# Tile 0 of a conditioned trunk kernel: layer-norm steps two groups sooner, conv banks freed in gate one

## What was changed

In gate one of tile 0 the four conv banks join the common pool at group 4, after the last conv chunk (group 3), where before they joined at group 4 of gate two. In gate two the layer norm's first step moves from group 4 to group 2, its second from 5 to 3, and its first four rows stand at groups 4 to 7 (before: two rows, at 6 and 7). In PO the remaining four rows stand at groups 0 to 3 (before: six, at 0 to 5). Computation, operations and all other stages stay as they are.

```diff
-        stage_G(0, 0, hooks((0, cv(6)), (3, md(SH2, 0)), (3, cv(7)), (7, md(SH2, 1))), chains)
-        stage_G(0, 1, hooks((1, step(lns)), (2, s_pool), (3, step(lns)), (4, lambda: conv_banks(True)), (4, step(lnp)), *[(j, step(mg0)) for j in (2, 3, 4, 5)],
-                            (5, step(lnp)), (6, step(lnp)), (7, step(lnp)), (6, step(mg1)), (7, step(mg1))))
+        stage_G(0, 0, hooks((0, cv(6)), (3, md(SH2, 0)), (3, cv(7)), (4, lambda: conv_banks(True)), (7, md(SH2, 1))), chains)
+        stage_G(0, 1, hooks((1, step(lns)), (2, s_pool), (3, step(lns)), (2, step(lnp)), (3, step(lnp)), *[(j, step(mg0)) for j in (2, 3, 4, 5)],
+                            *[(j, step(lnp)) for j in (4, 5, 6, 7)], (6, step(mg1)), (7, step(mg1))))
         load_x(1)
         n1 = norm1(1)
-        stage_PO(0, hooks(*[(j, step(mg1)) for j in range(2)], *[(j, step(lnp)) for j in range(6)], *[(j, step(n1)) for j in (1, 3, 5, 7)]))
+        stage_PO(0, hooks(*[(j, step(mg1)) for j in range(2)], *[(j, step(lnp)) for j in range(4)], *[(j, step(n1)) for j in (1, 3, 5, 7)]))
```

## What the kernel has to compute

```python
h = _rms(x) * (1.0 + sc1) + sh1                     # sc, sh, g come from silu(c) @ w_ada + b_ada
a_val, a_gate, u, ga, gb = split(h @ w_in)          # five times 1024 columns
a = a_val * sigmoid(a_gate)
conv = depthwise_conv(concat(conv_hist, a), conv_w) + conv_b        # 31 taps, causal
mu  = mean(conv, axis=-1)                           # layer norm over the 1024 channels
var = mean(square(conv - mu), axis=-1)
cn = (conv - mu) * rsqrt(var + EPS) * ln_g + ln_b
o_a = silu(cn) @ w_conv_out
pooled = trailing_means(concat(pool_hist, u), windows=(2, 4, 8, 16)) - u
o_b = (pooled @ pool_mix * pool_scale) @ w_pool_out
m = sigmoid(ga) * o_a + sigmoid(gb) * o_b
x = x + g1 * (m @ w_out)
h2 = _rms(x) * (1.0 + sc2) + sh2
x = x + g2 * (square(relu(h2 @ w_ff1)) @ w_ff2)
y = _rms(x) * final_g
```

## Baseline

| | us |
|---|---|
| median of 3 runs | 1210.86 |
| lowest and highest | 1209.73, 1212.89 |
| the profiled execution's own time | 1214.27 |
| its span on the profiled core (core 4) | 1211.1 |
| spans of the 8 cores | 1198.7 to 1211.1 |
| PE busy in the span | 1091.9 (90%) |
| DVE, ACT, POOL busy | 655.8, 541.7, 463.1 |

### Profiler output for the unedited kernel

The page is one execution under the profiler, slowest core; times in us unless marked ns, Lnnn a source line. Parts: engine busy times, 40 slices in busy tenths (PEclk is TensorE's granted clock), DMA queues, the critical chain, the costliest instruction groups (busy, mean ns, idle before and its releaser), DMA issues.

```text
span 1211.1 us, 24984 instructions; the slowest of 8 cores (1198.7 to 1211.1 us)
## 1 busy us (share of the span) xinstructions
PE 1091.9 (90%) x6354; PEld 515.0 (43%) x6354; DVE 655.8 (54%) x1025; ACT 541.7 (45%) x999; POOL 463.1 (38%) x413
## 2 busy tenths in 40 slices
PE   0599998869999999978999999999999999979995
PEld 0354554434454555433344444434444444424442
DVE  2211224425687776744599687645896886530002
ACT  3236882434456412634546313735464137156401
POOL 5124645164123235837312336664122256420011
PEclk9999997989999999988999999999999999979997
DMA  9999596499999999796889789783898635524422
GB/s 187 200 165 175 80 166 137 106 209 211 150 131 170 176 189 180 194 232 169 177 172 173 156 186 244 227 254 94 171 243 216 198 142 191 184 79 140 162 83 70
DMA packets 40685, 205.49 MB, mean 170 GB/s; under 512 B 4016, under 2 KB 4400, under 8 KB 26544
## 3 DMA queue, kind: packets, MB, share of 16 engines
q0 software_dynamic: 20160, 76.62, 43.7%
q1 hardware_dynamic: 20384, 127.28, 31.9%
HBM read 237.58 MB, written 45.34 MB: 234 GB/s over the span
## 4 chain that ended last, share of the span: by engine, by line
PE 80%; DMA 6%; ACT 4%; issue 3%; POOL 3%; DVE 2%; POOLq 0%; DVEq 0%; SPq 0%; ACTq 0%
PE ps L403 51%; PE ps L1139 18%; PE ps L736 7%; DMA xT<-xin 3%; DMA ring<-wblk 2%; PE ps L493 2%; POOL accN L467 1%; POOL dgp L724 1%; PE ps L741 1%; DMA yo<-xT 1%; ACT L498 1%; ACT r2f L996 0%; POOL tn L834 0%; ACT tq L477 0%; ACT s_t L668 0%
## 5 line engine op out<-in xcount | busy, mean ns | idle before, releaser
L796 DVE SCALAR_TENSOR_TENSOR ps<-aext,cw_sb,ps 128x512 f32<-128x512 bf16 x552 | 368.7, 748 | 5.7 <-PE ps L736 5.7
L403 PE MATMUL ps<-s_t,ring 128*128 128x512 bf16 x1280 | 295.1, 386 | 29.3 <-ACT s_t L836 22.1
L403 PE MATMUL ps<-h,ring 128*128 128x512 bf16 x1280 | 293.0, 386 | 21.3 <-DMA ring<-wblk 5.7
L1139 PE MATMUL ps<-r2f,ring 128*128 128x512 bf16 x1024 | 223.3, 379 | 0.0
L467 POOL TENSOR_TENSOR accN<-accN,tq 128x512 f32<-128x512 f32 x84 | 106.7, 1270 | 280.2 <-ACT tq L477 271.3
L403 PEld LDWEIGHTS ps<-s_t,ring 128*128 128x128 bf16 x1280 | 124.3, 99 | 183.1 <-issue 46.8
L403 PEld LDWEIGHTS ps<-h,ring 128*128 128x128 bf16 x1280 | 123.8, 99 | 175.8 <-issue 39.5
L343 POOL DMA_DIRECT2D ring<-wblk x72 | 53.0, 737 | 258.3 <-PE ps L403 188.0
L1139 PEld LDWEIGHTS ps<-r2f,ring 128*128 128x128 bf16 x1024 | 99.6, 98 | 119.0
L477 ACT ACTIVATE tq<-xT 128x512 f32<-128x512 f32 x84 | 51.0, 624 | 210.9 <-DVE xT L1143 184.8
L403 PE MATMUL ps<-pooled,ring 128*128 128x512 bf16 x512 | 114.9, 379 | 3.2 <-ACT ring L1019 1.8
(11 more groups left out here) (132 smaller groups left out, 949.6 us busy)
## 6 DMA issues: line engine op xcount, KB each, us to landing
ring<-wblk POOLq DMA_DIRECT2D x72, 1024.0 KB, 14.6
ring<-wscr SPq DMA_DIRECT2D x68, 1024.0 KB, 7.1
wscr<-ring SPq DMA_DIRECT2D x32, 1024.0 KB, 11.6
xT<-xin SPq DMA_DIRECT2D x8, 1024.0 KB, 11.1
yo<-xT SPq DMA_DIRECT2D x12, 512.0 KB, 4.0
yo<-xT SPq DMA_DIRECT2D x8, 256.0 KB, 3.9
ncs_old<-sconv SPq DMA_DIRECT2D x1, 1664.0 KB, 18.9
xT<-shist POOLq DMA_DIRECT2D x4, 272.0 KB, 32.4
```

The lines of the kernel that those rows point to most:

```text
L403: S.op("pe", lambda e, l=l, r=r, i=i: e.matmul(ps[:, c0:c1], lhsT=l, rhs=r, start=(i == 0), stop=(i == n - 1)), reads=lB + rB, writes=[pB])
L796: S.op("dve", lambda e, j=j, k=k, ps=ps: e.scalar_tensor_tensor(out=ps[:, 0:NT], in0=aext[:, j, k:k + NT], scalar=cw[:, j, k:k + 1], in1=p ...
L1139: S.op("pe", lambda e, k=k, pw=pw, slot=slot: e.matmul(pw[:, 0:NT], lhsT=slot[:, k * 128:(k + 1) * 128], rhs=r2f[:, k * 512:(k + 1) * 512] ...
```

## Expected

TensorE sets the time in tile 0, with idle waits in gate two and CO. CO 12 us sooner, less 3 us for weights, gives 9 us kept to the end: 1202 us, range 1194 to 1208.5.

## On the chip

The edit saved 0.87% of the run time.

The changed kernel takes 1200.6 us (median of 8 runs, 1199.24 to 1204.07) against 1211.15 us of the kernel before (8 runs, 1209.73 to 1212.89). The ratio is 0.9913, with a 95% interval of 0.9901 to 0.9925: 10.5 us less. In some executions the cores of one die show a lower granted clock and take longer; the times and ratios of this document leave those executions out.

The account below looks back on a forecast made before the run.

Parts of the forecast that it names:

- Gate two: Gate two of tile 0: the 6.0 us eviction wait and about 2 us of slow matmuls go, counted as 5 us.
- closer neighbours: VectorE and GpSimd: the sample's norm and pooling stand closer ahead of the layer norm, so 5 of 8 us count.
- Rows: CO's wait for layer-norm rows: last row ends near 248 us, not 256.4, taking 8 us, partly the same as gate two's.
- CO 12 us sooner: Start of CO in tile 0: gate two and the rows together make CO run 12 us sooner.
- Weights: CO and O: a sooner TensorE may run into weight blocks issued at 245.14 us; 3 us taken back.
- To the end: Whole kernel: the 9 us sum is kept to the end, as TensorE is busy 90% of the span.
- The rival: Gate two and O: ScalarE's rows delay evictions, TensorE stops for DMA at low clock, 1216 us; chance of slower 0.06.

## Review

### Why the prediction was right

**The main cause is the four banks in gate one.** With that alone, the layer norm left as it was, the kernel took 1200.1 us against 1210.2 (ratio 0.9917, 0.9897 to 0.9936). The whole change took 1200.6 against 1211.15 (0.9913, 0.9901 to 0.9925). The moved layer norm adds nothing measurable to the banks, and without them it made the kernel slower (1.0045, 1.0023 to 1.0066). The forecast had the sum right and the shares wrong: it gave 5 of its 12 us up to CO to the banks and the rest to the rows. That the time came out so close is in part luck, as the banks brought twice as much, and the early sums and the weights took most of the surplus back.

**Gate two: forecast 5 us sooner, measured 6.3 us at the start of PO (median of the cores), for reasons that partly cancel.** I had counted the 6.0 us wait for the eviction of the modulation half and 2 us of slow matmuls behind it, and took 3 us off for closer neighbours. The banks alone brought 10.1 us: 7.7 us by that wait with its slow clock, and 2.4 us by six waits of under 1 us each (3.6 us in all) that I had left out; with the four banks entering the pool behind the big wait, at group 2 of gate two, only those 2.4 us came. The early sums of the layer norm then cost 3.2 us. ScalarE stood 5.05 us for VectorE's steps of the sample norm, with the layer norm's root in its queue behind that, and TensorE waited 3.4 us for the bank that the root gives back. With the root ahead of the sample norm that wait vanished, and PO began 4.2 us sooner. The Trainium skill, in "Perfetto Trace Analysis" under "Matmul Optimizations", asks for all 8 PSUM banks to be in use; the runs agree, with a ratio of 0.9917 for four banks that join the pool in gate one and 0.9983 for the same banks at group 2 of gate two.

**Rows: forecast 8 us taken from CO's wait, measured 5.3 us (9.6 to 4.3), wrong in its condition.** The step said that if the next tile's input and the three weight issues keep their times, the last row ends near 248 us. They don't keep them: by the medians of the cores both came 6 us sooner, and with the banks alone 10 us, as PO did (6.3 and 10.1 us). The input's load stands behind the store of a weight block that TensorE has to merge first, and the weight issues stand on GpSimd behind work on that input. The last row ended at 244.9 us. That is also why CO still waited 10.7 us with the banks alone and nothing was lost by it: the whole chain had moved forward. What moving the rows does by itself, measured against the kernel with banks and sums early and rows late, is 6.7 us at the start of CO.

**CO 12 us sooner: measured 13.0 us** (median of the cores): 6.3 us up to PO, for 5 forecast, and 6.7 us from there, for 7.

**Weights: 3 us taken back, measured 3.2 us.** From the first group of CO to the first of O it is 21.0 us before and with the banks alone, and 24.2 us with the whole change. On the profiled core the second of the three weight blocks, the one that O begins with, was issued at about 241.2 us (one issue of 0.7 us behind 240.47):

```profile
DMA to landing us min/median/max: 15.5/26.1/31.5
...
267.64 3.55 PE L403 MATMUL ps<-pooled,ring 128*128 128x512 bf16 x8 [3.44 <-DVE sgs L1077]
```

The first line is for the three blocks, and the second block is the median: 241.2 and 26.1 give 267.3 us, and O's first group starts at 267.64. The row names VectorE's `sgs`, which O's first group doesn't read; the landing fits better. Other cores of the same execution show it outright, here cores 0 and 2:

```profile
268.54 1.89 PE L403 MATMUL ps<-pooled,ring 128*128 128x512 bf16 x8 [3.77 <-DMA ring<-wblk]
...
269.31 1.89 PE L403 MATMUL ps<-pooled,ring 128*128 128x512 bf16 x8 [3.09 <-DMA ring<-wblk]
```

All eight cores of the changed kernel have waits for weight blocks in CO and O (0.6 to 4.5 us on each), and no core of the kernel before or of the one with the banks alone has any. So what the rows won in CO beyond the banks, O waited away for its weights, and the next tile's A begins 10.3 us sooner with the banks alone and with the whole change. Weights are not the only limit there: with the next tile's input loaded early no core waited for them, and CO to O still took 23.4 us, with 2.9 us of waiting for GpSimd's sums of the next tile's squares on six cores.

**To the end: 9 us forecast, 10.5 measured, and kept.** The 10.3 us at the next tile's A are about the 10.5 us of the whole kernel. The rival (ScalarE's new rows delay gate two, TensorE stops for DMA in O, 1216 us) named the right places, as TensorE did wait 3.4 us in gate two behind ScalarE and 3.4 us at the start of O, but that took back only part of the gain; only without the early banks did it come out slower, at 1216.0 us.

### What to carry to other kernels

Ask of each buffer pool when its last owner leaves, and let the next stage have it there: four PSUM banks that had been free for about one stage were worth 10 us, and the same four, six groups later, 2 us. Before a wait downstream is taken as the prize, ask whether what ends it is paced by the engine that was just set free; such a wait moves along, costs nothing more, and takes nothing back. When one stage is pulled forward, look at the DMA issue behind it: here 6.7 us won by rows became 2.5, as the weights were issued no sooner (60.5 us behind the last conv chunk, and 60.2 us with the rows late).

### What the runs showed of the hardware

An add of VectorE over 15 elements per partition that takes 0.18 us took 2.68 us while GpSimd ran a series of adds on SBUF, and the modulation half's eviction stood right behind it. It did so in the kernel after, too, where it held nobody up:

```profile
180.93 0.18 DVE L926 TENSOR_TENSOR pooled<-stat,r2f 128x15 bf16<-128x15 f32 x1
...
192.63 2.68 DVE L926 TENSOR_TENSOR pooled<-stat,r2f 128x15 bf16<-128x15 f32 x1
193.09 2.75 POOL L587 TENSOR_TENSOR tp<-tp 128x256 f32<-128x256 f32 x6
...
195.24 0.21 DVE L514 TENSOR_TENSOR modT<-ps,bT_sb 128x68 f32<-128x68 f32 x1
```

Before, the same add took 2.68 us as well, at 192.67 us. So a part of the 6.0 us wait, 2.5 us by this row, was made by GpSimd; this is read from the trace and was not tried by itself. The Trainium skill, in "SBUF — State Buffer" under "SBUF: two separate sides", says that a VectorE operation with two SBUF inputs and a GpSimd operation that reads SBUF take turns for a shared pair of ports, and the loser blocks; the rows agree, with 2.68 us for 0.18.

The load of the next tile's input started 13.2 to 13.7 us after the row that issues the store of a weight block ahead of it on SyncE's queue had ended: at 234.01 behind 220.68 us before, 224.75 behind 211.06 with the banks alone, 213.39 behind 200.12 with the load recorded early. What holds it was not tried. Recorded at group 4 of gate two, the load came 15 us sooner, and the distance to the store was the same.

ScalarE's table load took 1.28 us each time. The Trainium skill gives about 1283 ns in "ScalarE: Activation LUTs", under "What ACT_TABLE_LOAD costs", and the rows agree.
